# Layer norm behind the mixtures: row sums from the additions, squares on ScalarE, another order of transposes

### Which function is being tuned?

```python
def layer_norm(x, gain, bias):
    mu = jnp.mean(x, axis=-1, keepdims=True)
    xc = x - mu
    var = jnp.mean(jnp.square(xc), axis=-1, keepdims=True)
    return xc * lax.rsqrt(var + LN_EPS) * gain + bias

for i in range(2):
    mix = retention_mixer(...) if i == 0 else swa_mixer(...)
    x = layer_norm(DEEPNORM_ALPHA * x + mix, ln_gain[i, 0], ln_bias[i, 0])
    ffn = hier_moe(...)          # top-1 group, top-2 experts of 4, SwiGLU
    x = layer_norm(DEEPNORM_ALPHA * x + ffn, ln_gain[i, 1], ln_bias[i, 1])
```

### Which lines change?

Each of the four additions of a round becomes an operation that also sums its row; a small operation adds the two halves' sums and scales them by -1/D. ScalarE squares both tiles, into `x_tok`; the table load for Exp is issued ahead of that in layer 0. `bn_stats` and `bn_aggr` go away here. On TensorE the filler count falls from 52 to 38, and the transposes and the first projections come in another order.

```diff
--- before.py
+++ after.py
@@ -142,9 +142,9 @@
         mean_var = sb("mean_var", [P, TT, 2])
         rstd = sb("rstd", [P, TT])
         var_eps = sb("var_eps", [P, TT])
-        row_sum = sb("row_sum", [P, 1])
-        neg_mean = sb("neg_mean", [P, 1])
-        row_squares = sb("row_squares", [P, 1])
+        row_sums = sb("row_sums", [P, TT, 2])
+        neg_mean = sb("neg_mean", [P, TT])
+        row_squares = sb("row_squares", [P, TT])
         minus_half = sb("minus_half", [P, 1])
 
         ident = cst[:, C_IDENT:C_IDENT + P]
@@ -234,7 +234,6 @@
             assert o == 8960, o
 
             zT = carve(work, 2816, KT, S)[0]
-            unread = carve(work, 0, D)[0]
 
             work = phase.enter_context(nc.sbuf_tensor("moe_parts", [P, 10240], F32R))
             x_parts, o = carve(work, 0, 2, TT, D)
@@ -1009,13 +1008,13 @@
                         last.then_inc(swa_w_used, 1)
 
 
-                keep_busy(7, 52)
-                for t in range(TT):
-                    for half in range(2):
-                        transpose_x(t, half)
-                        if (t, half) == (1, 0):
-                            project(0, 0)
+                keep_busy(7, 38)
+                transpose_x(0, 0)
+                transpose_x(0, 1)
+                project(0, 0)
+                transpose_x(1, 0)
                 project(1, 0)
+                transpose_x(1, 1)
                 project(0, 1)
                 project(1, 1)
                 for pieces in ((2, 3), (4, 5)):
@@ -1215,17 +1214,14 @@
                     act.wait_ge(swa_w_used, p - SPLIT_BUFS + 1)
                 af(swa_w_parts[:, p % SPLIT_BUFS, 0, :], swa_piece(p), ACT.Copy).then_inc(swa_w_high, 1)
 
-            def last_rows_stats(m, r):
-
-                rows = z[:, TT - 1, :]
-                act.wait_ge(m["z_added"], r * 3 + 3)
-                af(unread, rows, ACT.Copy, accum_out=row_sum[:, :]).then_inc(m["row_stats"], 1)
-                act.wait_ge(m["row_stats"], r * 3 + 1)
-                af(neg_mean[:, :], row_sum[:, :], ACT.Copy, scale=-1.0 / D).then_inc(m["row_stats"], 1)
-                act.wait_ge(m["row_stats"], r * 3 + 2)
-                af(unread, rows, ACT.Square, bias=neg_mean[:, :], accum_out=row_squares[:, :])\
-                    .then_inc(m["row_stats"], 1)
-                act.wait_ge(m["row_stats"], r * 3 + 3)
+            def row_stats(m, r):
+
+                for t in range(TT):
+                    act.wait_ge(m["z_added"], r * 3 * TT + 3 * t + 3)
+                    af(x_tok[:, t, :], z[:, t, :], ACT.Square, bias=neg_mean[:, t:t + 1],
+                       accum_out=row_squares[:, t:t + 1]).then_inc(m["row_stats"], 1)
+
+                act.wait_ge(m["row_stats"], r * TT + TT)
 
             def mixture(L):
                 m = M[L]
@@ -1279,12 +1275,12 @@
                                 af(onehotT[:, pair, :].rearrange("p (t n) -> p t n", t=TT),
                                    ps[:, j, 0:2 * (P + 2 * NE)].rearrange("p (t n) -> p t n", t=TT)[:, :, 0:P],
                                    ACT.Copy).then_inc(m["ohT_ready"], 1)
-                    last_rows_stats(m, r)
+                    if L == 0:
+                        af(silu_first[:, :], minus_half[:, :], ACT.Exp)
+                    row_stats(m, r)
 
             scale_rows(0)
             mixture(0)
-
-            af(silu_first[:, :], minus_half[:, :], ACT.Exp)
 
             for t in range(TT):
                 copy_xT(t)
@@ -1609,8 +1605,13 @@
 
                 def gain(t, half):
                     cols = slice(half * BANK, (half + 1) * BANK)
-                    centre, sign = (neg_mean[:, :], ALU.add) if t else (mean_var[:, t, 0:1], ALU.subtract)
-                    return stt(z[:, t, cols], z[:, t, cols], centre, ln_rows[:, 0, cols], sign, ALU.mult)
+                    return stt(z[:, t, cols], z[:, t, cols], neg_mean[:, t:t + 1], ln_rows[:, 0, cols],
+                               ALU.add, ALU.mult)
+
+                def variance(t):
+                    dve.wait_ge(m["row_stats"], rounds * TT + (t + 1 - TT))
+                    ts(var_eps[:, t:t + 1], row_squares[:, t:t + 1], 1.0 / D, LN_EPS, ALU.mult, ALU.add)\
+                        .then_inc(ln_stats, 1)
 
                 def scale(t, half):
                     cols = slice(half * BANK, (half + 1) * BANK)
@@ -1622,14 +1623,13 @@
                     if transposed_low:
                         transposed_low(i)
 
-                whole_stats(0)
+                variance(0)
                 dve.wait_ge(ln_in, 16 * (n + 1))
                 gain(0, 0)
                 then(gain(0, 1))
                 scale(0, 0)
                 scale(0, 1)
-                dve.wait_ge(m["row_stats"], rounds * 3)
-                ts(var_eps[:, 1:2], row_squares[:, :], 1.0 / D, LN_EPS, ALU.mult, ALU.add).then_inc(ln_stats, 1)
+                variance(1)
                 low(0)
                 gain(1, 0)
                 then(gain(1, 1))
@@ -1783,15 +1783,16 @@
                     def add_sum(t, half, nth):
                         cols = slice(half * BANK, (half + 1) * BANK)
                         dve.wait_ge(m["sums_done"], r * 4 + nth)
-                        return tt(z[:, t, cols], z[:, t, cols], ps[:, 2 * t + half, :], ALU.add)
-
-                    for half in range(2):
-                        add_sum(0, half, 1 + 2 * half).then_inc(m["z_added"], 1)
-                        dve.wait_ge(m["z_added"], r * 3 + half + 1)
-                        nc.vector.bn_stats(stats[:, 0, half, :], z[:, 0, half * BANK:(half + 1) * BANK])
-                    add_sum(1, 0, 2)
-                    add_sum(1, 1, 4).then_inc(m["z_added"], 1)
-                    dve.wait_ge(m["z_added"], r * 3 + 3)
+                        stt(z[:, t, cols], z[:, t, cols], 1.0, ps[:, 2 * t + half, :], ALU.mult, ALU.add,
+                            accum_out=row_sums[:, t, half:half + 1]).then_inc(m["z_added"], 1)
+
+                    for t in range(TT):
+                        add_sum(t, 0, 1 + t)
+                        add_sum(t, 1, 3 + t)
+                        dve.wait_ge(m["z_added"], r * 3 * TT + 3 * t + 2)
+                        ts(neg_mean[:, t:t + 1], row_sums[:, t, 0:1], row_sums[:, t, 1:2], -1.0 / D,
+                           ALU.add, ALU.mult).then_inc(m["z_added"], 1)
+                    dve.wait_ge(m["z_added"], r * 3 * TT + 3 * TT)
                 return rounds
 
             def swa_x_low_part(i):
```

### What does the profiler show before the change?

The page is one execution under the profiler, slowest core; times in us unless marked ns, Lnnn a source line. Parts: engine busy times, 40 slices in busy tenths (PEclk is TensorE's granted clock), DMA queues, the critical chain, the costliest instruction groups (busy, mean ns, idle before and its releaser), DMA issues.

```text
span 566.4 us, 7341 instructions
## 1 busy us (share of the span) xinstructions
PE 541.1 (96%) x2827; PEld 357.7 (63%) x2827; DVE 286.3 (51%) x498; ACT 196.1 (35%) x331; POOL 48.7 (9%) x55
## 2 busy tenths in 40 slices
PE   7999999999999998999999997999999999999991
PEld 4899789799777887545433435976687545433430
DVE  2677767648638567322221128699767322222127
ACT  3563343444435445212111114357634212111112
POOL 0300000000000001070000044000001070000001
PEclk9999999999999998999999999899998999999997
DMA  8999544545435573599999999991350599999921
GB/s 292 407 414 399 181 138 164 184 148 159 164 124 190 181 277 141 203 393 425 421 426 422 426 422 237 277 374 58 117 181 1 190 393 425 421 426 424 426 118 74
DMA packets 23171, 153.53 MB, mean 271 GB/s; under 512 B 2960, under 2 KB 3248, under 8 KB 5216
## 3 DMA queue, kind: packets, MB, share of 16 engines
q1 hardware_dynamic: 21520, 145.10, 67.5%
q0 software_dynamic: 1040, 6.26, 2.9%
q10 hardware_dynamic: 576, 1.70, 1.0%
HBM read 152.00 MB, written 1.05 MB: 270 GB/s over the span
## 4 chain that ended last, share of the span: by engine, by line
PE 87%; DVE 6%; ACT 2%; issue 2%; DMA 1%; DVEq 0%; SPq 0%; ACTq 0%
PE ps L751 20%; PE ps L594 14%; PE ps L773 10%; PE ps L536 8%; PE ps L822 5%; PE ps L921 5%; PE ps L784 5%; PE ps L660 4%; PE ps L671 3%; PE ps L1005 2%; PE ps L568 2%; DMA ring_low<-in_w_ret_in 1%; PE ps L721 1%; PE ps L761 1%; DVE z L1786 1%
## 5 line engine op out<-in xcount | busy, mean ns | idle before, releaser
L1381 DVE TENSOR_TENSOR ret_parts<-ring_low,ret_parts 128x1024 fp32r<-128x1024 f32 x61 | 74.6, 1224 | 64.7 <-ACT ret_parts L1110 64.5
L751 PE MATMUL ps<-ring_low,moe_work 128*64 128x512 f32 x400 | 100.2, 594 | 0.0
L1110 ACT ACTIVATE ret_parts<-ring_low 128x1024 fp32r<-128x1024 f32 x61 | 64.6, 1059 | 95.6 <-PE ps L594 50.6
L594 PE MATMUL ps<-ret_parts 128*128 128x512 f32 x336 | 78.8, 394 | 0.0
L594 PEld LDWEIGHTS ps<-ret_parts 128*128 128x128 f32 x336 | 62.9, 188 | 14.0 <-issue 1.0
L751 PEld LDWEIGHTS ps<-ring_low,moe_work 128*64 128x64 f32 x400 | 31.1, 137 | 54.0 <-issue 53.3
L1268 ACT ACTIVATE moe_parts<-ps 128x512 fp32r<-128x512 f32 x32 | 19.1, 597 | 122.1 <-PE ps L773 122.1
L1758 DVE TENSOR_TENSOR moe_parts<-ps,moe_parts 128x512 fp32r<-128x512 f32 x32 | 22.1, 692 | 75.5 <-ACT moe_parts L1268 75.5
L536 PE MATMUL ps<-ret_parts 128*128 128x256 f32 x384 | 46.7, 283 | 0.0
L536 PEld LDWEIGHTS ps<-ret_parts 128*128 128x128 f32 x384 | 46.3, 192 | 0.1
L773 PE MATMUL ps<-ring_low,moe_work 128*64 128x512 f32 x176 | 43.8, 598 | 0.0
(11 more groups left out here) (218 smaller groups left out, 635.6 us busy)
## 6 DMA issues: line engine op xcount, KB each, us to landing
ring_low<-in_w_moe_in SPq DMA_DIRECT2D x50, 1024.0 KB, 10.3
ring_low<-in_w_ret_in SPq DMA_DIRECT2D x22, 1024.0 KB, 11.6
ring_low<-in_w_moe_out SPq DMA_DIRECT2D x22, 1024.0 KB, 11.4
ring_high<-in_w_moe_in SPq DMA_DIRECT2D x14, 1024.0 KB, 10.5
ring_high<-in_w_moe_out SPq DMA_DIRECT2D x10, 1024.0 KB, 9.4
ring_low<-in_w_ret_out SPq DMA_DIRECT2D x8, 1024.0 KB, 4.9
ln_rows<-in_ln_rows POOLq DMA_DIRECT2D x4, 1024.0 KB, 12.5
ring_low<-in_w_swa_in SPq DMA_DIRECT2D x3, 1024.0 KB, 16.6
```

The source lines that it names most:

```text
L594: last = mm(ps[:, vg_bank(h, j, t), :], xT_parts[:, a, 2 * i + k, t * P:(t + 1) * P], w[:, b, k, :], start=(i == 0 and k == 0 and n == 0), ...
L751: last = mm(ps[e * SLOTS:(e + 1) * SLOTS, 4 + i % 2, :], xsT[:, half * KT // 2 + k, (2 * i + e) * SLOTS:(2 * i + e + 1) * SLOTS], w[e][:, ...
L1110: af(w_parts[:, p % SPLIT_BUFS, 0, :], ring_low[:, u % RET_RING, p % 2 * PIECE:(p % 2 + 1) * PIECE], ACT.Copy).then_inc(w_high, 1)
L1381: tt(w_parts[:, b, 1, :], ring_low[:, u % RET_RING, p % 2 * PIECE:(p % 2 + 1) * PIECE], w_parts[:, b, 0, :].bitcast(F32), ALU.subtract).th ...
```

### How long did it take before?

| | before |
|---|---|
| time, median of 3 | 565.75 us (565.51 to 567.16) |
| time of the profiled execution | 568.29 us |
| its span | 566.4 us |
| TensorE busy | 541.1 us (96%) |
| VectorE busy | 286.3 us (51%) |
| ScalarE busy | 196.1 us (35%) |
| granted TensorE clock, mean | 0.981 |

### What was predicted before the run?

Bound behind both mixtures by a serial tail (last sums, statistics, VectorE normalisation; behind the first also transposes, copies, first projection), not TensorE or loads. 565.75 - 3.6 (first mixture) - 0.6 (last) = 561.5 us, range 560.0 to 563.6.

### Did it help?

The edit saved 0.79% of the run time.

| | before | after |
|---|---|---|
| time, median | 565.75 us (565.51 to 567.65, 7 runs) | 561.69 us (560.53 to 564.26, 7 runs) |
| time of the profiled execution | 568.29 us | 561.69 us |
| its span | 566.4 us | 559.8 us |
| granted TensorE clock, mean | 0.981 | 0.988 |

The ratio is 0.9921 with a 95% interval of 0.9908 to 0.9933: 3.8 to 5.2 us less. In `kernel.py` after the change the lines of TensorE stand one lower (L703 is L702, L921 is L920), and VectorE's L1618 is L1619.

The account below looks back on a forecast made before the run.

Parts of the forecast that it names:

- the larger part is the order, as the first pass starts 4.1 us earlier, less about 1 us of new waits: Behind the first mixture: TensorE's first projection pass starts near 348.9 instead of 353.00, 4.1 us earlier; new waits lose about 1 us.
- Term for the clock, 0.6 us: First projection pass behind the first mixture: granted clock of 0.64 costs 0.6 us, most of which should return with shorter gaps.
- the first tile's rows come 0.75 us earlier, the second tile's transpose moves from 352.59 to about 351.0: Behind the first mixture: VectorE loses two 0.69 us statistics passes; with the table load moved, the second transpose reaches about 351.0.
- the table load moves into idle time and so helps: Behind the first mixture: the exponential's 1.28 us table load leaves its place before ScalarE's first transposed copy for idle time.
- Behind the last mixture: Statistics order acts alone: last normalisation about 0.7 us earlier if additions with row sums cost what plain ones do; counted 0.6 us.
- Behind the projections: From 356 on TensorE runs projections unbroken, so the shift should be kept; splitting the weights may give back a little.
- The other side: Fewer fillers and gapped projection passes keep the clock low, costing 5 us; time near 566.6, or 567.6; slower had chance 0.02.

### Why was the prediction right in sum and where its parts were off?

The forecast was 561.5 us with a range of 560.0 to 563.6 us; the kernel took 561.69 us against 565.75, a ratio of 0.9921 (0.9908 to 0.9933). That the sum came out so close is in part luck: of the larger terms, one was too large and one too small by nearly the same amount. Below, "the mark" is the start of the last scatter products of a mixture, and "the stretch" runs from the first mixture's mark to the end of the first 96 projection matmuls.

**The main cause.** TensorE no longer waits in one piece, 3.63 us, for the second token tile behind the first mixture. That wait cost twice: the work stood still, and the granted clock fell from full speed (2.4 GHz) to 0.64 over the next 3.5 us and 0.85 over the 3 us behind them, that is, it lay at the lower level (1.2 GHz) for part of these times. After the change it stays at 1.00. The stretch fell from 32.18 to 28.31 us, by 3.87 us, of which 1.52 us are the clock, 1.50 us the second tile's rows coming earlier (with the shorter filler ahead of the first tile) and 0.85 us the order itself. With TensorE's old order put back alone in the changed kernel it was 31.73 us and the kernel took 563.84 us; with the new order alone in the kernel before it was 29.81 us and 563.78 us. The order, with the clock that it saves, is thus worth 2.37 us of the stretch where it was put in and 3.42 us where it was taken out, and by the kernels' times about 2 us both ways. Most of that is clock, as 22 filler matmuls put into the wait of the old order showed: they left the order as it was and brought 2.57 us of the stretch back (29.16 us, kernel at 562.22 us, 1.62 us less). Each of these kernels was traced once. None of the six traces with the new order or with fillers in the wait shows a lower clock between 340 us and the end of the stretch; both with the old order and an empty wait do. The Trainium skill, "TensorE: Matmul & The Clock Gate", section "Part 1: The HAM clock gate", says that "the default state is throttled, and activity releases the throttle". By that rule the traces agree: behind the waits of 3.63 and 2.86 us the clock is low, and with fillers in them it is 1.00.

**Step "the larger part is the order, as the first pass starts 4.1 us earlier, less about 1 us of new waits": right in its times, wrong in what they are worth.** The first projection pass did come 3.94 us earlier, and the new waits were 0.84 and 0.35 us. But at full clock the order is worth 0.85 us only, and with the 1.50 us of the earlier rows 2.35 us, where the prediction counted 4.1 - 1 = 3.1 us. The second tile's transpose does not move by it, 11.49 us behind the mark with either order; one pass of 12 matmuls, about 1.5 us, is moved from behind it into the wait in front of it, and 0.65 us of that are given back further on. The traces show TensorE's weight loads waiting there for the split weights, 0.4 us in the changed kernel and 0.2 us with the old order and fillers; what the rest is stays open.

**Term for the clock, 0.6 us: too small.** It came from 12 slow matmuls against the pace of the 42 behind them (2.50 - 12 x 0.151 is 0.7 us rather than 0.6), and these were partly slow themselves, at a granted clock of 0.85 over the first 3 us. With 30 fillers in the wait of the kernel before, and nothing else changed, the stretch fell by 1.52 us (30.66 us; the kernel took 564.56 us, ratio 0.9973). The granted clock already said so: 3.5 x 0.36 + 3.0 x 0.15 = 1.7 us.

**Step "the first tile's rows come 0.75 us earlier, the second tile's transpose moves from 352.59 to about 351.0": right.** Counted from the mark, VectorE began to write the first tile's rows 0.74 us earlier (7.24 to 6.50 us), and the second tile's transpose came 1.51 us earlier, as did ScalarE's first copy (9.53 to 8.00 us). With the clock kept full by fillers in the wait, before and after, that is worth 30.66 - 29.16 = 1.50 us of the stretch. In the old order without fillers the traced stretches differ by 0.45 us only, since that trace lost 2.57 us to the clock and the one of the kernel before 1.52 us. It is one trace each, and the kernels' times say more: 563.84 against 565.75 us, of which 0.8 us belong to the last mixture.

**Step "the table load moves into idle time and so helps": it moved, but is worth nothing by itself.** With the load put back behind the statistics the stretch was 28.33 us and the kernel took 561.74 us, the same as with the change. With the old statistics the load did stand in front of the first copy: ScalarE's chain of sum, mean and square ended 0.17 us ahead of the load, and the copy began as soon as load and activation were through. What moving the load alone would have brought there was not measured. The early squares free the copy without it, and ScalarE then idles 2.06 us.

**The filler count, which the prediction did not count as a term, mattered.** With 52 instead of 38 fillers in the changed kernel the stretch grew by 0.86 us and the kernel took 562.60 us: the fillers then end after the rows are there, and the first tile's transposes come 0.92 us later.

**Behind the last mixture: right, a little small.** 0.6 us were counted and 0.79 us measured (13.98 to 13.19 us from the mark to the end). The last normalisation started 0.74 us earlier, where 0.7 was forecast, and an addition with a row sum took 0.68 us, as a plain one does. All kernels with the new statistics show it (13.16 to 13.22 us), and the two variants that keep the old ones don't (13.99 and 13.94 us).

**Behind the projections: kept, as forecast.** From the end of the stretch to the last mixture's mark it took 180.65 us before and 180.37 us after (180.36 to 181.43 us over all the kernels traced). 3.87 + 0.79 = 4.66 us lie within the interval of 3.8 to 5.2 us.

**The other side.** The fear was that 14 fewer fillers and passes with gaps leave the clock low. It was 1.00 in every stretch from 340.4 to 360 us of the changed kernel: gaps of 0.84 and 0.35 us did not bring it down, nor did one of 1.61 us in the kernel before with the new order alone.

### What carries over to other kernels?

A wait of TensorE has two prices, its length and the slower clock behind it; read both, the second from the granted clock of all stretches behind the wait, since slow work right behind it hides as a "normal" pace. Before crediting a reordering with the time by which its first instruction moves, ask what still ends last; and test it once with fillers in the wait, which separates order from clock. Where the clock falls now and then elsewhere too, compare traces from a mark and hold each difference against the medians: one trace gave 3.42 us for the old order, the medians 2.15 us. When several waits are removed together, put each back alone: here the place of the table load was worth nothing once another part was in.

### What did the runs show of the hardware?

- Row sums taken in VectorE's additions are cheap: the addition of 128x512 took 0.68 us with the sum and 0.68 us without. The `DVE_READ_ACCUMULATOR` of 0.08 us behind each overlaps the next addition: two additions with sums took 1.28 us (341.05 to 342.33), two plain ones 1.27 us. The `bn_stats` pass that went away took 0.69 us. On ScalarE the accumulator's read took 0.19 us.
- A table load put into a loop's body can bring others with it. With Exp loaded at the end of the first mixture's body, whose head had run with Silu's table until then, two more loads of 1.28 us appeared in the body (218.52 and 232.07 us, ahead of the first gathered copy and of the first Silu); with Exp outside the loop both were gone. Both stood in idle time of ScalarE. The Trainium skill, "ScalarE activation tables: per-element evaluation and per-set limits", section "Table sets in the compiler and the runtime", says that the back end places the table loads per block; the traces agree.
- A table load cost 1.28 us and little around it: in the kernel before with the new order, ScalarE's last instruction ended at 344.72, the load ran from 344.90 to 346.18 and the next activation began at 346.19. The Trainium skill, "ScalarE: Activation LUTs", section "What ACT_TABLE_LOAD costs", gives about 1283 ns, which the traces confirm, and about 1380 ns of draining beside it, 2.66 us in all; here the gap was 0.18 us, and the measurement decides.
- How much clock a wait costs did not follow its length. Behind a wait of 2.86 us the clock was 0.50 over 4 us, having fallen to 0.81 within the wait; behind the longer wait of 3.63 us in the kernel before it was 0.64 over 3.5 us, and 1.00 within the wait. This is one trace of each kernel.
